# Decoder trunk on eight cores: the sum of squares of the first norm on VectorE in place of GpSimd

**Trace summary.** One profiled execution on the slowest core, in us unless ns is written; L12 is line 12 of the kernel. 1 busy time (PEld: TensorE's weight loads), 2 busy tenths in 40 slices (PEclk: granted clock), 3 DMA queues, 4 the chain that ended last, 5 costly groups with the idle time before them and its releaser, 6 DMA issues.

```text
span 1084.7 us, 17279 instructions; the slowest of 8 cores (1078.8 to 1084.7 us)
## 1 busy us (share of the span) xinstructions
PE 1031.1 (95%) x7237; PEld 983.0 (91%) x7237; DVE 547.3 (50%) x764; ACT 396.5 (37%) x674; POOL 279.5 (26%) x232
## 2 busy tenths in 40 slices
PE   4899999999999999999999999999999898999896
PEld 3798787789999999999999999999999587999796
DVE  6665666654443342233342333344426524888864
ACT  7325545443322221122211222233216334766562
POOL 5332233202111100011100011124208422655562
PEclk9899999999999999999999999999999998999988
DMA  6511010112276222222223222222959101677760
GB/s 205 175 55 31 21 40 21 40 40 78 69 160 150 78 78 79 78 61 76 69 68 94 65 75 74 68 74 78 280 179 263 59 1 49 190 231 233 219 207 26
DMA packets 33759, 112.16 MB, mean 103 GB/s; under 512 B 4450, under 2 KB 5986, under 8 KB 33394
## 3 DMA queue, kind: packets, MB, share of 16 engines
q1 hardware_dynamic: 33298, 108.13, 33.9%
q0 software_dynamic: 384, 2.93, 0.8%
HBM read 107.42 MB, written 8.03 MB: 106 GB/s over the span
## 4 chain that ended last, share of the span: by engine, by line
PE 70%; DVE 14%; ACT 7%; issue 6%; POOL 3%; DMA 0%; DVEq 0%; SPq 0%; ACTq 0%; POOLq 0%
PE PS L1283 58%; PE PS L1466 3%; DVE SA L1006 3%; ACT SA L726 3%; DVE T L1238 2%; PE PS L1467 1%; PE PS L1574 1%; DVE SA L999 1%; ACT WH L653 1%; DVE T L1154 1%; ACT WMORE L653 1%; POOL QB L594 1%; DVE XL L939 1%; PE PS L1523 1%; DVE LL L951 1%
## 5 line engine op out<-in xcount | busy, mean ns | idle before, releaser
L390 DVE TENSOR_TENSOR WL<-RAW,WH 128x1024 fp32r<-128x1024 f32 (+1 forms) x124 | 173.1, 1398 | 133.1 <-ACT WH L653 132.9
L1283 PE MATMUL PS<-XH,WH 128*128 128x324 f32 (+1 forms) x1024 | 235.9, 312 | 0.0
L1283 PE MATMUL PS<-XH,WL 128*128 128x324 f32 (+1 forms) x1024 | 234.1, 310 | 0.0
L1283 PE MATMUL PS<-XL,WH 128*128 128x324 f32 (+1 forms) x1024 | 234.0, 310 | 0.0
L653 ACT CAST WH<-RAW 128x1024 fp32r<-128x1024 f32 (+1 forms) x137 | 139.9, 1022 | 129.9 <-PE PS L1283 123.9
L1283 PEld LDWEIGHTS PS<-XH,WH 128*128 128x128 f32 x1024 | 173.9, 189 | 10.0 <-issue 7.6
L1283 PEld LDWEIGHTS PS<-XH,WL 128*128 128x128 f32 x1024 | 172.5, 189 | 0.0
L1283 PEld LDWEIGHTS PS<-XL,WH 128*128 128x128 f32 x1024 | 171.9, 189 | 0.0
L534 POOL TENSOR_TENSOR GS<-GS,RB 128x648 f32<-128x648 f32 x22 | 34.9, 1585 | 379.2 <-ACT GS L778 379.2
L1283 PE MATMUL PS<-HH,WL 128*128 128x324 f32 x352 | 80.8, 311 | 0.0
L1283 PE MATMUL PS<-HL,WH 128*128 128x324 f32 x352 | 80.8, 311 | 0.0
(11 more groups left out here) (222 smaller groups left out, 1763.7 us busy)
## 6 DMA issues: line engine op xcount, KB each, us to landing
RAW<-in_w_gu SPq DMA_DIRECT2D x88, 512.0 KB, 3.8
RAW<-in_w_dn SPq DMA_DIRECT2D x32, 448.0 KB, 3.8
RAW<-in_w_dn SPq DMA_DIRECT2D x16, 512.0 KB, 4.0
RAW<-in_w_qB SPq DMA_DIRECT2D x12, 512.0 KB, 9.2
RAW<-in_w_qA SPq DMA_DIRECT2D x8, 512.0 KB, 3.8
RAW<-in_w_oA SPq DMA_DIRECT2D x8, 512.0 KB, 3.6
X<-in_xq SPq DMA_DIRECT2D x8, 324.0 KB, 7.6
XLOW<-in_xlow SPq DMA_DIRECT2D x8, 256.0 KB, 6.3
```

The source lines that it names most:

```text
L390: engine.tensor_tensor(lo[:, 0:nk * P], raw_slot(s), hi[:, 0:nk * P].bitcast(F32), ALU.subtract).then_inc(S[sem], 1)
L1283: ins = mm(PS[:, b + c, 0:width], w[:, k * P:(k + 1) * P], x[:, k, a:a + width], start=(k == 0 and n == 0), stop=(k == nk - 1 and n == 2))
```

**Old kernel.**

- median of 3 runs: 1088.61 us (1085.27 to 1088.91)
- span of the profiled execution, slowest core (core 7): 1084.7 us
- spans of all cores: 1078.8 to 1084.7 us
- busy: TensorE / VectorE / ScalarE / GpSimd: 1031.1 / 547.3 / 396.5 / 279.5 us
- mean granted TensorE clock, core 7 / the other cores: 0.982 / 0.986 to 0.987
- GpSimd's additions of squares, all norms (L493): 21 adds, 43.2 us busy

**Task.**

```python
def rms_norm(x, g):
    xf = x.astype(jnp.float32)
    y = xf * lax.rsqrt(jnp.mean(xf * xf, axis=-1, keepdims=True) + EPS)
    return y.astype(x.dtype) * g
...
hp = rms_norm(xp, g_attn[l])
qp, kp, vp = qkv_a(hp, w_qkv_a[l])
```

**Change tried.** GpSimd's loop over the eight chunks of the first norm is taken out. VectorE copies the first chunk's squares to SQS and adds those of the seven others, each right after that chunk's low parts. The four later norms keep their additions on GpSimd or VectorE as they were.

```diff
             nc.gpsimd.memset(QS[:], 0.0).then_inc(S["zero"], 1)
-            for k in range(KT):
-                accumulate(0, k, SQS[:], SQ[:, k % 2, :])
             pool.wait_ge(S["rb"], 2)
...
                 nc.vector.scalar_tensor_tensor(LL[:, k, :], XLOW[:, k % 4, :], gain(0, k), LH[:, k, :].bitcast(F32), ALU.mult, ALU.subtract)
                 rest(0, k, 0)
+                dve.wait_ge(S["sq"], k + 1)
+                if k == 0:
+                    nc.vector.tensor_copy(SQS[:], SQ[:, k % 2, :]).then_inc(S["sqs"], 1)
+                else:
+                    dve.wait_ge(S["sqs"], k)
+                    nc.vector.tensor_tensor(SQS[:], SQS[:], SQ[:, k % 2, :], ALU.add).then_inc(S["sqs"], 1)
             for m in range(3):
                 pre(m)
```

**Effect.** The kernel now needs 0.99% less time.

| | before | after |
|---|---|---|
| median of 5 runs | 1088.18 us (1085.27 to 1088.91) | 1077.32 us (1071.28 to 1078.52) |
| ratio, 95% interval | | 0.9901 (0.9872 to 0.9929) |
| span of the profiled execution | 1084.7 us | 1069.5 us |
| median span of die 0 / die 1 | 1080.0 / 1080.4 us | 1067.9 / 1068.5 us |
| start of the sums' matmuls, mean of 8 cores | 60.45 us | 49.44 us |

The kernel is 10.9 us faster.

A forecast was written before the change was run, and what follows sets the result against it. With GpSimd's hold on VectorE gone, TensorE's matmuls were to bound the first K projection: 19.8 us plus 18.3, 0.4 and 11.3 us end near 49.8 us, not 60.7; 1088.6 - 10.9 gives about 1078 us, range 1073 to 1083.

The forecast's parts named there:

- The main cause: First K projection: GpSimd's adds of squares slow VectorE fourfold, and TensorE stands 3.2 us ahead of each of chunks 4 and 5.
- one comparison: First K projection: VectorE's two instructions per chunk cost 0.7 to 0.9 us normally, 3.2 us each while GpSimd sums squares.
- VectorE's new load: First K projection: with adds of 1.4 us, a chunk costs VectorE about 2.9 us in place of 6.3.
- the last XL: First K projection: VectorE's final XL comes near 32 us in place of 40.6 us.
- TensorE as the new limit: First K projection: TensorE needs 2.8 us per chunk, nearly as slow as VectorE, and becomes the limit.
- thirteen half-chunks: First K projection: thirteen of sixteen half-chunks, about 1.41 us each, are left at 19.8 us; 18.3 us bring it to 38.1 us.
- The V slab: After the K projection: its 72 matmuls take 11.3 us and end near 49.8 us, before the change at 60.7 us.
- The lead is kept: After the V slab's matmuls: the rest shifts unchanged, so the 10.9 us gained stay, all on the chain that ends last.
- The strongest way to no gain: Later stages: a table or weight load or lower TensorE clock takes the lead back, leaving about 1087 us; within 0.5%: 0.11.
- VectorE's copy of the first squares: First K projection: the added copy costs 0.4 us ahead of the second slab's low part.
- the clock was assumed to rise near 19 us as before: First K projection: TensorE's clock is up near 19 us, as before the change, leaving full-clock matmuls from there.

**Why the prediction was right.**

It gave 1078 us (1073 to 1083), 10.9 us less than before; the kernel takes 1077.32 us, 10.9 us less than the 1088.18 us measured beside it.

**The main cause.** GpSimd's additions of squares held up VectorE's low-part instructions, for whose result TensorE waited. With the additions left out on every engine the kernel took 1076.2 us. With seven such additions on GpSimd put back, on a spare tile that nobody waits for, it took 1087.49 us, ratio 1.0 (0.9981 to 1.002) to the kernel before: LL and XL rose from 0.75 and 0.89 us to 3.15 and 3.26 us, and TensorE's waits for XL from 0.4 to 8.2 us. So what the change gains is the absence of GpSimd's additions beside VectorE's instructions. That ScalarE and the sums no longer wait for GpSimd's results has no gain that can be seen: the sums start at 60.0 us in that run and at 60.45 us in the kernel before, in the mean of the cores, which differ by up to 2.4 us in one execution.

**What was read from the profile.** The prediction rested on one comparison: the same instruction on the same tile took 0.74 us before GpSimd began to add and after it had stopped, and 3.2 us in between. That sufficed to know the price of an engine that looked harmless (GpSimd was busy 26% of the span). What the rows did not show, the manner of the hold, came from a run: with each addition cut in two, VectorE's instructions took 1.92 to 2.06 us in place of 3.15 to 3.26, and the time fell to 1080.73 us. VectorE finishes about one instruction for each of GpSimd's, so the length of GpSimd's instruction counts. The Trainium skill, page "SBUF — State Buffer", section "Who interferes with whom", says that a VectorE instruction with two inputs in SBUF contends with a GpSimd instruction that reads SBUF, by a lock and not by shared bandwidth. LL and XL read two tiles in SBUF, and the run with halved additions agrees in kind: the length of GpSimd's instructions moved the hold. But the two engines did not simply take turns: an addition of 1152 columns (2.8 us, an estimate scaled from 1.59 us for 648) and an LL or XL after it would take some 3.6 us, and the pair took 3.09 us. No run here separates GpSimd's reads from its writes.

**VectorE's new load.** An addition was scaled to 1.4 us from a subtraction of 1024 columns; it took 1.36 us, and the next instruction started 1.28 us after it. A chunk was put at about 2.9 us and took 2.74 us; the last XL was put near 32 us and ended at 32.2 us.

**TensorE as the new limit.** The prediction let TensorE's own matmuls set the pace: thirteen half-chunks (one slab's nine matmuls of one chunk) of 1.41 us from 19.8 us on. In the trace thirteen are left at 19.55 us, and the V slab's first matmul follows them at 37.89 us: 18.34 us for the 18.3 written. The V slab, put at 11.3 us, took 11.40 us (37.89 to 49.29 us). VectorE is just fast enough, 2.74 us per chunk against TensorE's 2.82 (18.34 / 13, twice): without its seven additions the kernel took 1076.2 us, as good as with them.

**The lead is kept.** The sums start at 49.44 us in the mean of the cores in place of 60.45 us, 11.0 us earlier, and the medians are 10.9 us apart. From the sums on, the chain has the same pieces as before: 1.95 us of sums and 18.36 us of matmuls. The strongest way to no gain was that a later load or a lower clock in the dense stages takes the lead back; neither did.

**Terms that were off and nearly cancelled.** The prediction added 0.4 us for VectorE's copy of the first squares ahead of the second weight slab's low part. At most 0.1 us of it was paid: ScalarE's cast of that slab ends at 12.76 us (11.73 + 1.03), and VectorE's low part starts at 12.85 us, right behind the copy. And the clock was assumed to rise near 19 us as before; after the change the matmuls run at full clock (0.40 us) from 17.9 us on, before from 19.4 us. Against both stands a later beginning, the first matmul at 12.40 us in place of 11.56 us in the two profiled cores, where after the change ScalarE's first high part of XLOW waits for its load until 9.2 us. The prediction had the sums start near 49.8 us; they start at 49.29 us on that core. That these differences left only 0.5 us is luck.

**What to carry to other kernels.**

Compare the durations of one instruction on one tile in two stretches of the trace: where it is four times as long in one, look at what GpSimd does there, even if no semaphore joins the two engines. Work moved off GpSimd can cost its new engine less than it gives back: here 9 us of VectorE additions, which hide behind TensorE, took away a hold of some 2.4 us from each VectorE instruction that ran beside GpSimd's. Where the work has to stay on GpSimd, shorter instructions hold VectorE for less: seven additions in halves gave 6.8 us back, at the price of 5.3 us more GpSimd time.

**What was not expected.**

A VectorE instruction need not be large to be held, nor read two tiles. In the attention stage of the kernel after the change, VectorE's copy of 128x4 elements, which reads one tile, takes 1.63 us while GpSimd multiplies a tile of 128x1024. GpSimd's timeline, 110 to 118 us:

```profile
112.28 1.90 POOL L524 TENSOR_TENSOR SA<-SA,RDEN 128x1024 f32<-128x1024 f32 x1 [3.92 <-DVE RDEN L1030]
```

and VectorE's, 111 to 115.5 us:

```profile
112.12 0.54 DVE L1046 TENSOR_TENSOR AOL<-PS,AOH 128x384 fp32r<-128x384 f32 x1
112.57 1.63 DVE L1003 COPY SA<-NSINK 128x4 f32<-128x4 f32 x1
114.12 0.47 DVE L1010 CUSTOM_DVE_ANT_0 SA<-PS,DTAB,NSINK 128x256 f32<-128x256 f32 x1
```

This copy ends as GpSimd's multiplication does (114.20 and 114.18 us), and so do all thirteen of the copy's sixteen instances that start during a multiplication, within 0.04 us and after 0.60 to 1.63 us. The three that start outside one take 0.15 to 0.17 us. All sixteen (least, median and greatest duration in ns, first and last start in us):

```profile
L1003 DVE COPY SA<-NSINK x16: 151/610/1632, 75.9 to 209.0; 128x4 f32<-128x4 f32 x16
```

The copy also stands with its full 1.63 us on the chain that ended last. The subtraction in front of it, with one input in PSUM, took 0.54 us although the multiplication had begun. All this is read from the trace; no run changed it.

GpSimd pays too, but less. Its addition of 648 columns takes 1.59 us in a later norm, where VectorE is idle for nearly all of it; scaled by columns, an estimate, that is 2.8 us for 1152 columns and 1.41 us for 576. Beside VectorE's low parts the whole additions took 2.88 to 3.08 us and all but the last of the halves 1.64 to 1.84 us; two of them, from the start of the first to the end of the second:

```profile
20.40 3.75 POOL L510 TENSOR_TENSOR VA<-VA 128x576 f32<-128x576 f32 x2
```

So one of GpSimd's instructions lost up to about 0.4 us, and one of VectorE's 1.2 us beside the halves and 2.4 us beside the whole additions.
